# Key products of the last phases with one operand in PSUM, value rounds dealt into waits, and mingled rows of tile 1

**Profile.** The page is one execution under the profiler, slowest core; times in us unless marked ns, Lnnn a source line. Parts: engine busy times, 40 slices in busy tenths (PEclk is TensorE's granted clock), DMA queues, the critical chain, the costliest instruction groups (busy, mean ns, idle before and its releaser), DMA issues.

```text
span 3015.1 us, 26084 instructions
## 1 busy us (share of the span) xinstructions
PE 1900.0 (63%) x9857; PEld 1191.7 (40%) x9857; DVE 1597.0 (53%) x2984; ACT 275.6 (9%) x434; POOL 1327.4 (44%) x1160
## 2 busy tenths in 40 slices
PE   5879857838858776657687676777454785003533
PEld 2469523327836335444264236453232372000100
DVE  4253386575844526867312336865765256884033
ACT  1111010010110010010100101011110000000000
POOL 0000012443623555645322444466764225887774
PEclk8889978967879887777798787888677897555875
DMA  7430586964768997767999888698989657899997
GB/s 269 168 128 1 203 293 218 345 216 133 231 218 287 325 339 251 251 214 237 335 340 326 301 284 310 237 353 322 325 306 360 240 187 288 302 326 384 409 409 315
DMA packets 296712, 828.10 MB, mean 275 GB/s; under 512 B 45951, under 2 KB 57135, under 8 KB 296589
## 3 DMA queue, kind: packets, MB, share of 16 engines
q0 software_dynamic: 165888, 604.05, 55.3%
q1 hardware_dynamic: 120132, 218.02, 20.6%
q10 hardware_dynamic: 10568, 4.38, 0.6%
HBM read 816.05 MB, written 10.31 MB: 274 GB/s over the span
## 4 chain that ended last, share of the span: by engine, by line
PE 33%; DVE 21%; DMA 20%; POOL 14%; issue 7%; ACT 3%; PEld 1%; SPq 0%; ACTq 0%; DVEq 0%; PEldq 0%; POOLq 0%
PE psum L1908 31%; POOL arena L709 9%; DVE arena L1096 6%; DMA arena<-in_peer_v,idx_v 6%; DVE arena L1113 6%; POOL wring L709 5%; DMA wring<-in_ada_w 2%; DMA wring<-in_gla_w_in 2%; DMA wring<-in_rw_w_rkv 2%; DMA out<-arena 2%; DMA wring<-in_peer_wq 2%; PE psum L1926 1%; DMA vring<-mod_d 1%; ACT arena L755 1%; DVE hT L1096 1%
## 5 line engine op out<-in xcount | busy, mean ns | idle before, releaser
L709 POOL DMA_INDIRECT arena<-in_peer_u,idx_u x476 | 631.1, 1326 | 952.1 <-DVEq L1692 411.0
L1908 PE MATMUL psum<-arena 128*32 128x512 f32 (+7 forms) x3666 | 615.5, 574 | 400.8 <-DMA arena<-in_peer_v,idx_v 163.8
L1113 DVE CUSTOM_DVE_ANT_0 arena<-arena,hc 128x1024 f32<-128x1024 f32 x476 | 565.2, 1224 | 261.8 <-DMA arena<-in_peer_u,idx_u 221.3
L709 POOL DMA_INDIRECT arena<-in_peer_v,idx_v x428 | 433.4, 1013 | 604.5 <-PE psum L1908 444.0
L1908 PEld LDWEIGHTS psum<-arena 128*32 128x32 f32 (+2 forms) x3666 | 318.1, 170 | 624.9 <-issue 477.5
L1908 PE MATMUL psum<-pick,ident 128*128 128x256 f32 x1046 | 268.4, 412 | 48.6 <-DVEq L1364 40.0
L1908 PE MATMUL psum<-wring,arena 128*32 128x512 f32 (+3 forms) x808 | 230.1, 693 | 85.5 <-DMA wring<-in_peer_v,idx_v 42.3
L1908 PEld LDWEIGHTS psum<-pick,ident 128*128 128x128 f32 x1046 | 211.1, 208 | 138.5 <-issue 58.9
L1908 PE MATMUL psum<-wring,hT 128*128 128x512 f32 (+1 forms) x480 | 185.2, 544 | 12.5 <-DMA wring<-in_gla_w_in 10.3
L1908 PE MATMUL psum<-hT,wring 128*128 128x128 f32 (+3 forms) x1312 | 178.1, 299 | 13.7 <-DMA wring<-in_peer_wq 4.0
L1908 PEld LDWEIGHTS psum<-hT,wring 128*128 128x128 f32 (+1 forms) x1312 | 167.0, 199 | 35.1 <-issue 19.6
(11 more groups left out here) (224 smaller groups left out, 1819.2 us busy)
## 6 DMA issues: line engine op xcount, KB each, us to landing
wring<-in_ada_w SPq DMA_DIRECT2D x24, 2048.0 KB
wring<-in_peer_wq SPq DMA_DIRECT2D x20, 2048.0 KB
wring<-in_rw_w_rkv SPq DMA_DIRECT2D x12, 2048.0 KB
wring<-in_gla_w_in SPq DMA_DIRECT2D x12, 2048.0 KB
wring<-in_rw_wo SPq DMA_DIRECT2D x6, 2048.0 KB
vring<-mod_d SPq DMA_DIRECT2D x22, 512.0 KB
wring<-in_gla_wo SPq DMA_DIRECT2D x4, 2048.0 KB
arena<-in_peer_u,idx_u POOLq DMA_INDIRECT x476, 6.1
```

The lines of the kernel that those rows point to most:

```text
L709: pool.indirect_dma_start(slot(s, n), None, v_rows if side else u_rows, bass.IndirectOffsetOnAxis(index, 0)).then_inc(rows_landed[s], 16)
L1113: dve.tensor_tensor_reduce(slot(s, n), slot(s, n), hc[:, t, :], 1.0, 0.0, MUL, ADD, acts[:, (3 * li + t) % 2, col:col + 1]).then_inc(rows_ ...
L1908: return nc.tensor.matmul(out, lhsT, rhs, start=start, stop=stop)
```

**Old kernel.**

- median of 3 runs: 3005.95 us (3002.08 to 3012.62)
- profiled execution, its time: 3016.86 us
- its span in the trace: 3015.1 us
- TensorE busy: 1900.0 us (63%)
- VectorE busy: 1597.0 us (53%)
- GpSimd busy: 1327.4 us (44%)
- moved by DMA: 828.10 MB, mean 275 GB/s
- gathers of key rows into `arena`, GpSimd: 476, 1326 ns each
- gathers of value rows into `arena`, GpSimd: 428, 1013 ns each
- key products in `arena`, VectorE: 476, 1224 ns each

**Reference program.**

```python
def block(xt):
    q = (xt @ wq).reshape(PEER_BLOCK, PEER_HEADS, 2, PEER_HALF).astype(f32)
    s = jnp.einsum('thpk,hpnk->thpn', q, subkeys.astype(f32))
    ...                                    # two top-16 lists, their 256 sums, top 16 of these
    gate = jax.nn.softmax(sc, axis=-1)
    ue = jnp.take(u, expert, axis=0)       # key rows
    act = jax.nn.gelu(jnp.einsum('thed,td->the', ue, xt).astype(f32), approximate=False)
    ve = jnp.take(v, expert, axis=0)       # value rows
    return jnp.einsum('the,thed->td', (gate * act).astype(xt.dtype), ve)

# in _trunk, for each of the two layers
hc = _rmsnorm(x, P['norm2_g'][li]) * (1.0 + sc2) + sh2
x = x + gt2 * _peer(hc, P['peer_wq'][li], P['peer_subkeys'][li], P['peer_u'][li], P['peer_v'][li])
# at the end
y = _rmsnorm(x, P['final_g'])
```

**Modification.** Phase (1, 1), layer 1's tile 1, joins `MINGLED`. Its key products and those of layer 1's sample read the normed row from PSUM columns 0 to 2047, into which VectorE copies it first. VectorE's closing part is put in another order: 16 key products go ahead of `add_experts(1, 0)`, and `weigh`, `build` and `last_norm(0)` stand elsewhere among the products. TensorE gets `rounds_now(n)`, which does up to n of the open value rounds at once: 3 at the end of `core(1)`, 1 or 4 behind the output product of `out`, and 1 or 2 in each query block of an `out` with the sample in it. TensorE's and ScalarE's closing parts follow the mingled order.

```diff
--- before.py
+++ after.py
@@ -52,7 +52,7 @@
     return sum(spans_of(u) for u in (0, 1, SAMPLE)) * li + sum(spans_of(u) for u in range(t))
 
 
-MINGLED = ((1, 0),)
+MINGLED = ((1, 0), (1, 1))
 
 
 def asked_columns(tiles):
@@ -1066,9 +1066,8 @@
             for tiles in ((0,), (1, SAMPLE)):
                 gla_mixer(tiles)
                 out(1, tiles)
-            gelu(1, 1, 0)
+            weights_due(1, 1, 0)
             root(rstd[:, 0, 0:1])
-            deal_weights(1, 1, 0)
             weights_due(1, 1, 1)
             weights_due(1, SAMPLE, 0)
             for t in (1, SAMPLE):
@@ -1101,6 +1100,9 @@
             def stt(out, i0, sc, i1, o0, o1, s=None):
                 done(dve.scalar_tensor_tensor(out=out, in0=i0, scalar=sc, in1=i1, op0=o0, op1=o1), s)
 
+            def hidden(li, t):
+                return psum[:, (t - 1) * D:t * D] if li and t else hc[:, t, :]
+
             def row_product():
 
                 li, t, col = at
@@ -1110,7 +1112,7 @@
                 g, use = place_of(n)
                 s = g * GRP + j
                 dve.wait_ge(rows_landed[s], 16 * (use + 1))
-                dve.tensor_tensor_reduce(slot(s, n), slot(s, n), hc[:, t, :], 1.0, 0.0, MUL, ADD,
+                dve.tensor_tensor_reduce(slot(s, n), slot(s, n), hidden(li, t), 1.0, 0.0, MUL, ADD,
                                          acts[:, (3 * li + t) % 2, col:col + 1]).then_inc(rows_used[s], 1)
 
             def open_rows(li, t, first, count, rate, paired=False):
@@ -1778,14 +1780,17 @@
                 scaled((t,), vec())
                 dve.sem_inc(y_ready, 1)
 
+            for t in (1, SAMPLE):
+                done(dve.tensor_copy(hidden(1, t), hc[:, t, :]))
+            open_rows(1, 1, 0, 72, 0)
+            rest_rows(56)
             add_experts(1, 0, add_tmp)
-            open_rows(1, 1, 0, 72, 0)
-            rest_rows(8)
+            rest_rows(6)
+            weigh(1, 1, 0)
+            rest_rows(3)
+            build(1, 1, 0)
+            rest_rows()
             last_norm(0)
-            rest_rows(4)
-            weigh(1, 1, 0)
-            rest_rows()
-            build(1, 1, 0)
             open_rows(1, 1, 72, 56, 0)
             weights_due(1, 1, 1)
             open_rows(1, SAMPLE, 0, SHORT, 0)
@@ -1854,6 +1859,11 @@
 
             def serve(work=1.0, product=False):
                 for _ in range(stream.due(work, product)):
+                    value_round()
+
+            def rounds_now(n):
+                for _ in range(min(n, stream.left)):
+                    stream.left -= 1
                     value_round()
 
             def rest_values(filler=5):
@@ -2254,6 +2264,8 @@
                 bufs.kept = None
                 for _ in END_MODS[t]:
                     modulation()
+                if t == 1:
+                    rounds_now(3)
                 operands()
                 turn(y, for_scalar()).then_inc(psum_for_scalar, 1)
 
@@ -2373,9 +2385,8 @@
                     last.then_inc(psum_for_vector, 1)
                 for b in held:
                     release(b, psum_for_vector, nfv[0])
-                for _ in range(min(stream.left, 4) if li and tiles[0] else 0):
-                    stream.left -= 1
-                    value_round()
+                if tiles[0]:
+                    rounds_now(4 if li else 1)
                 raise_clock(36 if li and tiles[0] == 0 else 12)
                 h_turned(tiles)
                 pe.wait_ge(keys_loaded, w.next(keys_loaded, 16))
@@ -2399,6 +2410,8 @@
                                 last = mm(ps[:, i * wide:i * wide + max(cols, P)], wring[:, b, k, i * P:(i + 1) * P], rows, k == 0, k == KD - 1)
                         last.then_inc(psum_for_scalar, 1)
                         asked = nfa[0]
+                        if SAMPLE in tiles:
+                            rounds_now(2 if li else 1)
                     if blk:
                         pe.wait_ge(scalar_drained, nfa[0] - (1 if blk < 4 else 0))
                         ps = for_vector()
@@ -2470,8 +2483,10 @@
                 gla_mixer(tiles)
                 out(1, tiles)
             fan_weights(1, 1, 0)
+            open_values(1, 1, 0, 16)
+            rest_values(0)
             fan_weights(1, 1, 1)
-            open_values(1, 1, 0)
+            open_values(1, 1, 0, 16, 16)
             rest_values(0)
             open_values(1, SAMPLE, 0)
             rest_values(0)
```

**Effect.** Run time went down by 1.6%.

The changed kernel takes 2961.28 us (median of 4 runs, 2957.78 to 2972.27), against 3009.28 us for the kernel before in the same comparison: a ratio of 0.9844, with a 95% interval of 0.9811 to 0.9876. That is 48 us, or 1.6%, less. Its profiled execution took 2963.4 us, with a span of 2961.6 us.

A forecast was written before the change was run, and what follows sets the result against it. The prediction took the stream of gathered expert rows to bound the kernel where the change acts. Its terms summed as 40 - 7 + 5 = 38 us off 3006 us, 2968 us, stated as 2970 us, range 2948 to 2992 us.

The forecast's parts named there:

- The largest term: Tile 1's key rows behind the last choice: with the operand in PSUM, gathers stream at 409 GB/s, 40 us less.
- less 7: Same stretch: 7 us taken off, for first mingled value rounds holding ring places and two added copies of 1.2 us each.
- second reading: Single gathers: 1.98 us beside a product with both operands in SBUF, 0.98 us beside an operation reading one from PSUM.
- The mingled order as a helper: Second half of tile 1: mingling gives VectorE only every second round of gathers; no size of its own.
- nothing for the single rounds dealt out in layer 0: Layer 0: the single value rounds dealt out there were counted as no gain.
- a net 5 us from the fan-out: Last fan-out: nearly all of VectorE's 19.90 us wait can go, query blocks grow by six rounds; net gain 5 us.

**Why the forecast held as a whole and two of its terms did not.**

The kernel was forecast at 2970 us (2948 to 2992) and takes 2961.28 us, 48 us less than before in its own comparison, where the forecast had 38 us. The largest term was right in cause and size. That the sum came within 9 us is in part luck, since of the two terms that missed, one gave 20 us more than forecast and the other some 5 to 10 us less.

**The main cause: gathers blocked by key products with two SBUF operands.** The forecast was that behind the last choice the gathers of key rows ran at 224 to 349 GB/s only because GpSimd's gather took 1.98 us beside a product with both operands in SBUF, and that with one operand in PSUM the stream would reach the 409 GB/s of the value stretch: 40 us, less 7. That held. The stretch from the last choice to the end went from 458.6 to 423.7 us, 34.9 us less, and its gathers of key rows take 0.94 us beside the products. With the products alone reading SBUF again, the kernel took 2985.89 us, 24.6 us more, and the stretch 20.6 us more, with gathers of 1.99 us back. So the operand carries 20.6 to 28.9 us of the 34.9 us, the latter where the rows are not mingled either.

The forecast's second reading did not show what it was taken for. It set the slow gathers against one of 0.98 us (2955.70 us) beside a sum that reads PSUM. That gather starts 0.08 us ahead of the sum, and 1.07 us behind the start of a product with both operands in SBUF. The gather before it took 0.98 us too, with only such products beside it, as the timeline of the kernel before shows:

```profile
2953.35 1.23 DVE L1113 CUSTOM_DVE_ANT_0 wring<-wring,hc 128x1024 f32<-128x1024 f32 x1
2954.42 0.98 POOL L709 DMA_INDIRECT wring<-in_peer_v,idx_u  x1 [0.31 <-issue]
2954.63 1.23 DVE L1113 CUSTOM_DVE_ANT_0 wring<-wring,hc 128x1024 f32<-128x1024 f32 x1
```

The cause that it named is the right one, but it is the kernel with the operand back in SBUF that shows it, and not that pair of lines.

**The mingled order as a helper.** The forecast named it beside the operand, as relief for VectorE. It is nearly idle: with layer 1's tile 1 not mingled the kernel took 2963.72 us, 2.4 us more. Behind the last choice the traces give it 10.4 us where the operand is in SBUF and 2.1 us where it is in PSUM, since both relieve the same gathers. The new order of the closing work on VectorE and ScalarE is left with 3.9 us. How the three share the 34.9 us rests on one trace each of the kernels with the operand in SBUF; that the operand is the largest part rests on timed runs too.

**The step that failed: "nothing for the single rounds dealt out in layer 0".** The rounds dealt out in layer 0 brought 20 us. They are three at the end of `core(1)`, the part of the mixer that works on tile 1, which the forecast does not name apart, and six single ones in the output stages of tile 1 and the sample. In the kernel before, VectorE stood for 32.37 us in the sample's mixer, ahead of the sum of tile 0's experts, until TensorE had done the last value rounds of tile 0; it was busy for 0.03 us of that time. The rounds pulled forward cut that wait to 6.24 us. With all dealt rounds of layer 0 taken out, the kernel took 2980.84 us, 19.6 us more, and both waits were back (32.41 us, and 17.13 us ahead of the sum of tile 1's experts). With only the three of `core(1)` kept it took 2964.46 us, with a first wait of 12.62 us, so these three are nearly the whole of the gain. They cost next to nothing, as TensorE stood there for 26.67 us in the kernel before, waiting for VectorE. Of the six others, the five in the sample's output stage end the second wait, of 17.35 us, and pay for it: that stage grew from 115.4 to 144.7 us, and what follows it shrank by 21.5 us (215.3 to 193.8). The forecast looked at waits only in layer 1's last output stage; a look at VectorE's longest waits over the whole span would have shown the one of 32 us.

**The term that was mis-sized: a net 5 us from the fan-out.** The forecast was that the wait of 19.90 us for the last fan-out would nearly go, and that the query blocks, TensorE's products of the last output stage that VectorE waits for before it can choose, would grow by less; it set no time on the eight value rounds put into them. The wait fell to 1.98 us. But the first choice came 19.4 us later behind the mixer's output. In that stretch TensorE's products for value rounds took 15.4 us more (26.0 to 41.4), and its waits for value rows to land 8.2 us more (20.8 to 29.0); only 3.9 us came back, from filler products (`raise_clock`). The last output stage took 372.2 us instead of 370.7 us, and with those eight rounds taken out the stage took 369.2 us and the kernel 2956.74 us, 4.5 us less, a difference inside the scatter. The term was 0 to -5 us instead of +5.

By the stages 34.9 + 20.0 - 1.5 = 53.4 us were gained where the change acts, by the medians 48 us; the profiled execution of the kernel before took 3016.86 us, 10.9 us more than its median of 3005.95 us.

**What to carry to other kernels.**

Where GpSimd gathers while VectorE works, look at the duration of single gather instructions beside each kind of VectorE operation: 1.98 us against 0.94 us named the cause here, and moving one of two SBUF operands to PSUM, for two copies of 1.24 us, removed it. Once the stream runs at the DMA engines' rate, further relief of the same kind is worth little (here 2.1 us for the mingled order, against 10.4 us without the operand in PSUM), so such parts should be timed with the other in place.

Work pulled forward pays where it ends a wait and is itself put into time in which its engine stands idle. Three rounds put into a wait of TensorE's of 27 us gave 16 us by the medians (2980.84 - 2964.46); fourteen others, most of them put into blocks that VectorE was itself waiting for, gave back what they brought.

**What the runs showed of the hardware that was not expected.**

A product with two SBUF operands does not always slow the gather beside it. In the kernel before, in the sample's key rows, VectorE is busy for 35.71 of 37 us with the same products (2920 to 2957 us), and yet the gathers take 0.98 us. Its timeline there:

```profile
2943.11 1.23 DVE L1113 CUSTOM_DVE_ANT_0 arena<-arena,hc 128x1024 f32<-128x1024 f32 x1
2944.17 0.98 POOL L709 DMA_INDIRECT arena<-in_peer_v,idx_u  x1 [0.30 <-issue]
2944.26 0.08 DVE L1113 DVE_READ_ACCUMULATOR2_ANT acts<- 128x1 f32 x1
2944.39 1.23 DVE L1113 CUSTOM_DVE_ANT_0 arena<-arena,hc 128x1024 f32<-128x1024 f32 x1
```

There each product starts 1.28 us behind the last, not 1.15 us, and the gather starts near a product's end, 0.22 us ahead of the next. In the slow stretch the gather starts 0.04 us behind a product's start. So it is where the gather starts, more than how busy VectorE is, that costs the microsecond. A gather that starts further into a product shows what lies between:

```profile
2562.13 1.22 DVE L1113 CUSTOM_DVE_ANT_0 arena<-arena,hc 128x1024 f32<-128x1024 f32 x1
2562.49 1.68 POOL L709 DMA_INDIRECT arena<-in_peer_u,idx_u  x1 [14.86 <-DVE acts L1113]
```

In the kernel before, 382 gathers start within 1.15 us of the start of such a product. Sorted by how far behind it they start:

| start behind the product's, us | gathers | duration, us |
|---|---|---|
| under 0.1 | 83 of 95 | 1.95 to 2.00 |
| under 0.1 | 12 of 95 | 0.94 |
| 0.3 to 0.4 | 96 | 1.66 to 1.75 |
| 0.6 to 0.8 | 18 | 1.26 to 1.43 |
| 1.0 to 1.15 | 96 | 0.94 to 1.05 |

Up to 1.05 us, and but for those twelve, start and duration add up to 2.02 to 2.05 us each time: a gather behaves as if held until 1.1 us into the product, and then takes its usual 0.94 us. Beside the twelve of 0.94 us it was the product that took longer, 1.26 to 1.30 us instead of 1.22 us. In the kernel after, the 148 gathers that start during a product with its operand in PSUM take 0.93 to 0.95 us, wherever they start.

This also says why the slow stretch lasted. A held gather of 1.98 or 1.99 us and its 0.30 us of issue take as long as two products, 2.29 us, and so the next gather again starts 0.04 or 0.05 us behind a product: twelve in a row from 2564.47 us on. The table sorts gathers as they fell; no run shifted their starts by itself.

The operand in PSUM made the product no slower: 1220 ns on average over the 80 products in `arena` of the kernel after that read it, against 1225 ns over the 396 with both operands in SBUF.
